# One core's 128 own tokens handled as two groups of 64, with the expert gathers of the first group issued during the token mixer of the second

### Which function is being tuned?

```python
h = rmsnorm(x, g_pre_mix) * (1.0 + scale1) + shift1          # scale, shift, gate: silu(c) @ w_ada + b_ada
proj = h @ w_in                                               # q, k, v of both attentions, indexer, two gates
y_sb = stick_breaking_attention(q_sb, k_sb, v_sb) @ w_up_sb   # 8 heads, strictly causal
y_sa = dsa_attention(q_sa, k_sa, v_sa, q_ix, k_ix, w_ix) @ w_up_sa   # best 256 causal keys of each query
y = (sigmoid(gate_sb) * y_sb + sigmoid(gate_sa) * y_sa) @ w_out
x = x + gate1 * rmsnorm(y, g_post_mix)
h = rmsnorm(x, g_pre_ffn) * (1.0 + scale2) + shift2
q = (h @ w_query).reshape(n_tok, 8, 2, 128)                   # PEER: 8 heads, two halves
s = einsum('nhpd,hpkd->nhpk', q, sub_keys)                    # 128 keys each, best 16 x 16, best 16 of the pairs
act = softmax(top_s) * gelu(einsum('cd,chkd->chk', h, expert_in[eid]))
y = einsum('chk,chkd->cd', act, expert_out[eid])              # 8 x 16 experts of each token
x = x + gate2 * rmsnorm(y, g_post_ffn)
```

### What does the change do?

Own tokens 0 to 63 of a core (positions 0 to 511) become group 0, the other 64 group 1. Group 0 needs the keys and values of the first 512 tokens only, so the kernel does the first half of the small, key and value projections, attention, projections, norms and routing for group 0, and then the same for group 1 with the second half of the projections. Own tokens that were on 128 partitions are now on 64; where two things can share an instruction, they are put on the two halves (two attention heads, two column halves of a projection, two expert heads). A gather tile still has 128 rows of 8 KB, now pick k of heads c and c+4 for 64 tokens, and there are still 128 tiles, 64 for each group. The factor matrix is one operation of VectorE on 128x64 in place of 128x128 and adds the two heads, so that a product of TensorE with it gives 64 rows of output. The weights for small, key, value, up, out and query projections and the expert keys are used in both groups; all of them are loaded twice. While group 1 is in the mixer, the tiles of group 0 are worked off at fixed places in each engine's program (`BEFORE`, in tiles done). Group 0 has 6 row buffers, group 1 has 12. ScalarE loads the table of exp and ln again after a gelu. The buffers' places are shared out anew.

```diff
-ROWBUFS = 11
+G = OWN // 2
+GT = NT // 2
+PAIRS = NHEAD // 2
+RPG = PH // 2
+TILES = RPG * PK
...
+LOADS = {"ada0": ("ring0", 1), "ada1": ("ring1", 1), "ada2": ("ring2", 1), "qix": ("ring0", 2), "qsb": ("ring1", 2),
+         "qsa": ("ring2", 2), "small0": ("ring0", 3), "ksb0": ("ring1", 3), "gate0": ("ring2", 3), "gate1": ("ring0", 4),
+         "gate2": ("ring2", 4), "gate3": ("ring0", 5), "vsb0": ("ring1", 4), "up00": ("ring1", 5), "up10": ("ring2", 5),
+         "out00": ("ring0", 6), "out10": ("h_first", 1), "q00": ("ring1", 6), "q20": ("ring2", 6), "q10": ("ring0", 7),
+         "q30": ("ring1", 7),
+         "small1": ("ring0", 8), "ksb1": ("ring1", 8), "vsb1": ("ring0", 9), "up01": ("ring1", 9), "up11": ("ring0", 10),
+         "out01": ("kv_first", 1), "out11": ("ring1", 10), "q01": ("kv_last", 1), "q21": ("ring0", 11),
+         "q11": ("kv_first", 2), "q31": ("ring1", 11)}
...
+BEFORE = {"small": (3, 4, 6, 7), "turn": 8, "ksb": (9, 15, 17, 19), "index": (9, 10, 10, 11, 11, 12, 12, 13),
+          "vsb": (21, 23, 25, 27), "sb": (29, 31, 33, 35, 37, 39, 41, 43), "sa": (45, 46, 47, 48), "sa_tail": 49,
+          "up": (50, 51), "merge": 52, "out": (53, 54), "norm": 55, "query": (56, 57, 58, 59)}
+BEST_AT = 13
+ROUTE_AT = (0, 0, 4, 33, 57, 66, 76, 90)
+STORE_AT = 72
+LAG_ACT, LAG_PE = 1, 2
...
+FIRST_SLOTS = 6
+SECOND_ORDER = (6, 7, 4, 5, 8, 9, 0, 1, 10, 11, 2, 3)
+def slot_of(j):
+    return j % FIRST_SLOTS if j < TILES else SECOND_ORDER[(j - TILES) % len(SECOND_ORDER)]
...
+           "pair": (a % G == b % G) * 1.0}
...
         @block.tensor
+            def tiles_to(count):
+                while weighed[0] < count:
+                    j = weighed[0]
+                    pe.wait_ge(sem("diag_done"), j + 1)
+                    for v in range(2):
+                        last = pe.matmul(ps[of_side(v), Y_BANK[j // TILES], :], diag[j % DIAGS],
+                                         rows[slot_of(j)][:, D + v * HALF:D + (v + 1) * HALF], start=(j % TILES == 0),
+                                         stop=(j % TILES == TILES - 1), skip_group_check=True)
+                    last.then_inc(sem("y_done"), 1)
+                    weighed[0] += 1
+            def catch_up(s, at):
+                if s:
+                    tiles_to(at - LAG_PE)
...
+            def sb_scores(s, n):
+                i = sb_step(s, n)
+                tile, w_q, q0 = columns(s, n)
...
+            def sum_pair(i):
+                pe.wait_ge(sem("squared"), i + 1)
+                pe.matmul(ps[:, 5 if i < 4 else 6, 0:1], pair, norm[i][:, 0:1], start=True, stop=True).then_inc(sem("pair_summed"), 1)
...
+            def queries(s, c):
+                    for r in range(2):
+                        for k in range(KC):
+                            at = (c % 2 * 2 + r) * P
+                            last = pe.matmul(ps[:, 4 + c % 2, (2 * u + r) * G:(2 * u + r + 1) * G], w[:, k, at:at + P], h2T(k),
+                                             start=(k == 0), stop=(k == KC - 1))
...
+            after_attention(0)
+            for t in range(GT, NT):
+                catch_up(1, BEFORE["small"][t - GT])
+                small_tile(t)
+            catch_up(1, BEFORE["turn"])
+            turn_keys(1)
+            for j in range(4):
+                catch_up(1, BEFORE["ksb"][j])
+                sb_keys(1, j)
...
         @block.scalar
+            def tiles_to(count):
+                while weighed[0] < count:
+                    j = weighed[0]
+                    act.wait_ge(sem("dot_done"), j + 1)
+                    act.activation(gelus[:, j:j + 1], dots[:, j:j + 1], ACT.Gelu).then_inc(sem("gelu_done"), 1)
+                    weighed[0] += 1
+                    other_set[0] = True
+            def log_exp_set():
+                if other_set[0]:
+                    load_act_set(nc, act, NATURAL_LOG_EXP)
+                    other_set[0] = False
...
         @block.vector
-                dve.tensor_scalar(diag[j % DIAGS], ident, gelus[:, j:j + 1], gates[:, j:j + 1], ALU.mult,
-                                  ALU.mult).then_inc(sem("diag_done"), 1)
+                dve.tensor_scalar(diag[j % DIAGS], pair[:, 0:G], gelus[:, j:j + 1], gates[:, j:j + 1], ALU.mult,
+                                  ALU.mult).then_inc(sem("diag_done"), 1)
+            def tiles_to(count):
+                while weighed[0] < count:
+                    j = weighed[0]
+                    slot = slot_of(j)
+                    dve.wait_ge(sem(f"row_in{slot}"), 16 * (len(uses_before(j)) + 1))
+                    in_row = rows[slot][:, 0:D]
+                    dve.tensor_tensor_reduce(in_row, in_row, h2d[j // TILES], 1.0, 0.0, ALU.mult, ALU.add,
+                                             dots[:, j:j + 1]).then_inc(sem("dot_done"), 1)
+                    if j:
+                        weigh(j - 1)
+                    weighed[0] += 1
...
+            def best(s, rounds):
+                who, wide = of_side(s), slice(0, (s + 1) * HALF)
+                for _ in range(rounds):
+                    order(dve.max(top8[who, :], work[who, wide]))
+                    order(dve.match_replace(work[who, wide], top8[who, :], work[who, wide], TAKEN))
...
+            route(0, 0)
+            keep_double(0)
+            route(0, 1)
+            tiles_to(ROUTE_AT[2])
+            route(0, 2)
+            tiles_to(BEFORE["turn"])
+            turn_small(1)
+            tiles_to(BEFORE["ksb"][0])
+            keep_sa_keys(1)
+            zero_failures(1)
+            for h in range(NHEAD):
+                tiles_to(BEFORE["index"][h])
+                add_index_part(1, h)
+            dve.wait_ge(sem("score_added"), 2 * NHEAD)
+            for r in range(TOPK // 8):
+                tiles_to(BEST_AT + r)
+                for n in range(NT):
+                    if BEST_AT + r == BEFORE["sb"][n]:
+                        failures(1, n)
+                    if BEST_AT + r == BEFORE["sb"][n] + 1 and n + 1 < NT:
+                        add_failures(1, n)
+                if BEST_AT + r == ROUTE_AT[3]:
+                    route(0, 3)
+                best(1, 1)
+            mask_rest(1)
+            smallest(1, 0)
+            for i in range(PAIRS):
+                tiles_to(BEFORE["sa"][i])
+                if i + 1 < PAIRS:
+                    smallest(1, i + 1)
+                scale_prob(1, i)
+                keep_turned(i)
+            tiles_to(BEFORE["sa_tail"])
+            keep_sa_output(1)
+            after_attention(1)
+            tiles_to(BEFORE["query"][0])
+            keep_double(1)
+            tiles_to(ROUTE_AT[RPG])
+            route(1, 0)
+            for c in range(1, RPG):
+                if ROUTE_AT[RPG + c] > STORE_AT and weighed[0] < STORE_AT:
+                    tiles_to(STORE_AT)
+                    add_normed(4, 0, bank(7), y1[1], 3, "out_ready")
+                tiles_to(ROUTE_AT[RPG + c])
+                route(1, c)
+            tiles_to(2 * TILES)
+            weigh(2 * TILES - 1)
+            add_normed(5, 1, bank(0), y1[1], 3, "out_ready")
...
         @block.gpsimd
+            for j in range(2 * TILES):
+                s, at = divmod(j, TILES)
+                c = at // PK
+                if at == 0:
+                    pool.wait_ge(sem("eid_ready"), (RPG + 1) * s + 1)
+                elif at == PK // 2 or at % PK == 0:
+                    pool.wait_ge(sem("eid_ready"), (RPG + 1) * s + 2 + c)
+                slot, before = slot_of(j), uses_before(j)
+                if before:
+                    pool.wait_ge(sem("y_done"), before[-1] + 1)
+                elif slot in (2, 3):
+                    pool.wait_ge(sem("out_done"), 2)
+                elif slot in (4, 5):
+                    pool.wait_ge(sem("q_done"), 2)
+                elif slot in (6, 7):
+                    pool.wait_ge(sem("sa_done"), 2 * PAIRS)
+                elif slot in (8, 9):
+                    pool.wait_ge(sem("q_done"), RPG + 2)
+                elif slot in (10, 11):
+                    pool.wait_ge(sem("q_done"), 2 * RPG)
+                pool.indirect_dma_start(rows[slot], None, I["experts"],
+                                        bass.IndirectOffsetOnAxis(ap=eid[:, j:j + 1], axis=0)).then_inc(
+                    sem(f"row_in{slot}"), 16)
```

More of the change, by code:

```diff
@@ L179, in hybrid_block @@
[L179 to L186, removed]
@@ new lines, in sb_keys @@
+            def sb_keys(s, j):
+                loaded(pe, f"ksb{s}")
+                w = weights_of(f"ksb{s}", KC)
+                if s == 0 and j == 0:
+                    pe.wait_ge(sem("qixT_ready"), 1)
+                if j == 2:
+                    pe.wait_ge(sem("kT_act"), s + 1)
+                if j == 3:
+                    pe.wait_ge(sem("ksb_read"), 4 * s + 1)
+                for k in range(KC):
+                    last = pe.matmul(bank(KSB_BANK[j]), w[:, k, j * P:(j + 1) * P], h_half(s, k), start=(k == 0), stop=(k == KC - 1))
+                last.then_inc(sem("ksb_done"), 1)
```

(90 more changed lines are left out.)

1573 lines of the change are left out of this document (812 added, 761 removed).

### What does the profiler show before the change?

The page is one execution under the profiler, slowest core; times in us unless marked ns, Lnnn a source line. Parts: engine busy times, 40 slices in busy tenths (PEclk is TensorE's granted clock), DMA queues, the critical chain, the costliest instruction groups (busy, mean ns, idle before and its releaser), DMA issues.

```text
span 790.9 us, 6495 instructions; the slowest of 8 cores (787.4 to 790.9 us)
## 1 busy us (share of the span) xinstructions
PE 630.4 (80%) x2196; PEld 321.3 (41%) x2196; DVE 505.4 (64%) x1069; ACT 173.2 (22%) x399; POOL 173.3 (22%) x167
## 2 busy tenths in 40 slices
PE   3799998999999999999667686686764857648665
PEld 3745654444444476546443332333322323213221
DVE  6516765999997554224694674946749567585444
ACT  1327513101021376403120110201102010010002
POOL 0100000000000112000615334153341533515400
PEclk9999999999999999999889999899997997979999
DMA  8999474215914630187799999999999999999994
GB/s 262 330 340 320 163 266 159 106 54 188 308 61 141 206 107 1 54 266 266 246 335 341 341 341 328 341 340 347 326 340 338 341 339 336 336 336 337 341 340 150
DMA packets 28691, 206.09 MB, mean 261 GB/s; under 512 B 3697, under 2 KB 3697, under 8 KB 7153
## 3 DMA queue, kind: packets, MB, share of 16 engines
q0 software_dynamic: 21312, 153.63, 56.9%
q1 hardware_dynamic: 7344, 52.04, 20.0%
q10 hardware_dynamic: 2, 0.02, 0.0%
HBM read 205.14 MB, written 0.52 MB: 260 GB/s over the span
## 4 chain that ended last, share of the span: by engine, by line
PE 51%; DMA 29%; DVE 11%; issue 4%; ACT 3%; POOL 1%; SPq 0%; DVEq 0%; ACTq 0%
DMA kv_room<-in_experts,eid 12%; PE ps L706 12%; DMA h_room<-in_experts,eid 11%; PE ps L415 7%; PE ps L517 7%; PE ps L386 6%; PE ps L439 3%; DMA ring<-in_w_ada_cols 3%; DMA ada_room<-in_experts,eid 3%; PE ps L613 2%; PE ps L636 2%; PE ps L525 1%; PE ps L463 1%; PE ps L498 1%; PE ps L528 1%
## 5 line engine op out<-in xcount | busy, mean ns | idle before, releaser
L706 PE MATMUL ps<-kv_room,h_room 128*128 128x512 f32 x232 | 114.4, 627 | 46.2 <-DVE h_room L1282 46.2
L706 PE MATMUL ps<-h_room 128*128 128x512 f32 x192 | 100.3, 662 | 61.3 <-DVE h_room L1282 61.3
L1289 DVE CUSTOM_DVE_ANT_0 kv_room<-kv_room,later 128x1024 f32<-128x1024 f32 x58 | 71.0, 1225 | 60.1 <-DMA kv_room<-in_experts,eid 59.9
L939 ACT ACTIVATE h_room<-h_room 128x1 f32<-128x1 f32 x128 | 26.0, 203 | 306.0 <-DVE h_room L1289 306.0
L1289 DVE CUSTOM_DVE_ANT_0 h_room<-h_room,later 128x1024 f32<-128x1024 f32 x48 | 58.8, 1225 | 51.9 <-DMA h_room<-in_experts,eid 51.8
L706 PEld LDWEIGHTS ps<-kv_room,h_room 128*128 128x128 f32 x232 | 43.0, 197 | 115.3 <-DVE h_room L1282 74.5
L1349 POOL DMA_INDIRECT kv_room<-in_experts,eid x58 | 69.2, 1194 | 88.6 <-PE ps L706 85.4
L1349 POOL DMA_INDIRECT h_room<-in_experts,eid x48 | 54.2, 1130 | 153.7 <-PE ps L706 101.9
L706 PEld LDWEIGHTS ps<-h_room 128*128 128x128 f32 x192 | 37.2, 208 | 120.5 <-DVE h_room L1282 85.1
L1055 DVE SCALAR_TENSOR_TENSOR ada_row<-ada_room,small_sb,ada_row 128x512 f32<-128x512 f32 x64 | 48.1, 752 | 14.4 <-DMA ada_room<-in_w_ada_rest 12.0
L1306 POOL DMA_DIRECT2D ada_room<-in_w_ada_rest x16 | 8.7, 545 | 221.3 <-DVE ada_row L1055 160.3
(11 more groups left out here) (212 smaller groups left out, 812.2 us busy)
## 6 DMA issues: line engine op xcount, KB each, us to landing
ada_room<-in_w_ada_rest POOLq DMA_DIRECT2D x16, 1024.0 KB, 6.0
ring<-in_w_gate SPq DMA_DIRECT2D x4, 2048.0 KB, 11.8
ring<-in_w_ada_cols SPq DMA_DIRECT2D x3, 2048.0 KB, 18.5
ring<-in_w_query SPq DMA_DIRECT2D x3, 2048.0 KB, 12.9
h_room<-in_xT SPq DMA_DIRECT2D x16, 256.0 KB, 18.2
ring<-in_w_up SPq DMA_DIRECT2D x2, 2048.0 KB, 12.9
ring<-in_w_out SPq DMA_DIRECT2D x2, 2048.0 KB, 9.9
ring<-in_w_qix SPq DMA_DIRECT2D x2, 1024.0 KB, 25.3
```

Of the source, the lines that this page charges most:

```text
L706: last = pe.matmul(bank(half), diag[j % DIAGS], rows[j % ROWBUFS][:, D + half * HALF:D + (half + 1) * HALF], start=(j == 0), stop=(j == NP ...
L939: act.activation(gelus[:, j:j + 1], dots[:, j:j + 1], ACT.Gelu).then_inc(sem("gelu_done"), 1)
L1289: dve.tensor_tensor_reduce(in_row, in_row, h2, 1.0, 0.0, ALU.mult, ALU.add, dots[:, j:j + 1]).then_inc(sem("dot_done"), 1)
```

### What were the times without the change?

| what | value |
| --- | --- |
| median time of 3 runs | 820.6 us (820.36 to 821.8) |
| span of the profiled execution, slowest core | 790.9 us (the 8 cores: 787.4 to 790.9) |
| busy: TensorE, VectorE, ScalarE | 80%, 64%, 22% of the span |
| moved by DMA | 206.09 MB, mean 261 GB/s |
| DMA rate from 400 to 700 us | 337 to 339 GB/s, DMA engines 99% busy |
| DMA rate from 280 to 320 us | 28 GB/s |
| first gather issued | 376.94 us |

### What did the forecast say?

The old kernel was taken as DMA-bound from its first gather, the new second mixer as VectorE-bound. 275 + 293 + 200 + 13.5 = 781.5 us of span, plus 29.7 us outside it, gave 811 us, range 781 to 842 us.

### What happened to the run time?

Change in run time: +16.8%.

The changed kernel takes 959.5 us (956.4 to 970.3, 6 runs) against 820.5 us (819.4 to 821.9, 6 runs): a ratio of 1.168 (1.1645 to 1.1716), slower by 139 us. The kernel before has two levels of its own, 792 us where no core shows a lowered clock in the mixer and about 820 us where some do; its profile shown ahead of the prediction is of the first level, the comparison of the second.

The account below looks back on a forecast made before the run.

Parts of the forecast that it names:

- The first gather at about 275 us: Stage before group 0's first gather: halved picking, indexer, attention, up and out take 102 us off the old 376.9 us.
- VectorE, not DMA, sets the second mixer, 293 us from first gather to first gather: Group 1's mixer: VectorE's work plus serial chains take 293 us, longer than group 0's gathers, so DMA idles at its end.
- Its sum of VectorE's work, 242 us: Second mixer: VectorE busy 242 us with tiles 74 us, picking 78 us, and scores, attention, routers and norms some 90 us.
- 200 us and 13.5 us from the first gather of group 1 to the end: Last stage: group 1's 64 gather tiles at 3.13 us each take 200 us, then 13.5 us from last landing to span end.
- The time exceeds the span by 29.7 us: Whole kernel: measured time was taken to exceed the profiled span by 29.7 us, added to a span of 781.5 us.
- The way to the other side: Second mixer: engines' fixed orders make each wait for others' tiles and table loads; 320 us there, time 838 us.
- 74 us for the tiles: VectorE in the second mixer: 57 dot products and factor matrices of group 0's tiles at about 1.3 us each.

### Why the change made the kernel slower, and where the prediction failed

The main cause: the mixer of the second 64 tokens takes too long to pay for what it hides. In the changed kernel the first gather of group 0 is issued at 318.9 us, the first of group 1 at 740.4 us, and from there to the end it is 216.3 us (64 tiles of gathers and the last norm). To end where the kernel before does, at 820.5 us, the middle stage would have to take 282 us (820.5 less 2.8 us outside the span, 318.9 and 216.3). It takes 421.5 us, 139 us more, which is the whole loss. With the tiles of group 0 kept out of this stage, the first picks of group 1 (the rows that its gathers fetch) were still ready only 302 us after the first gather. So even tiles that cost nothing would have left the kernel 20 us slower.

The other 119 us have three parts:

- *The tiles, about 74 us, or 1.4 us for each of 54.* From the first gather to the picks it was 298.7 us without them (median of the eight cores, at a granted clock of 0.95 to 1.00 in the projections of group 1) and 372.6 us with them, on the four cores at 0.96.
- *The clock, about 20 us.* The other four cores of the same execution were at 0.77 there and needed 393 to 400 us for the same. They set the kernel's time: their spans were 950.5 to 956.7 us, those of the four at 0.96 906.8 to 933.8 us. Half a chunk of the value projection took 8.62 us on the first and 7.08 us on the others.
- *The queue of gathers, 24.8 us.* The picks of group 1 were ready at 715.7 us and its first gather was issued at 740.4 us. GpSimd issues gathers in the order of the program. The last four of group 0 (at 710.5, 719.8, 729.1 and 738.5 us) each waited for a buffer that a tile product of TensorE frees, and TensorE has these products in its own order between the query products of group 1. Seven of the eight cores show 24.7 or 24.8 us, one 22.7 us. No run changed this order, so what another would give back is open.

Halving the tokens does not halve the mixer. Key and value projections split fairly between the groups (90 us for the second without tiles), but the second group still has 8 attention steps (75 us), sparse attention (33 us), and up, out, norms and router (46 us), and the rest of group 0's query products stand ahead of it (56 us, at a granted clock of 0.50). A query product set of 2 heads for 64 tokens takes 7.3 us at the full clock and there are 8 of them, where the kernel before has 3.7 to 3.8 us for each of 8 heads of 128 tokens: twice the work of loading weights into the array for the same result.

The steps of the prediction:

- *The first gather at about 275 us.* It came at 318.9 us, 44 us late. The last piece of the modulation sum waited 11.6 us for its transfer and ended at 232.7 us; the attention of group 0 then took 44 us, its up and out projections and norm 21 us, and the first query product 13.9 us, at the lower level of the clock (0.50 is 1.2 GHz, 1.00 is 2.4 GHz). The prediction took a lump off the old time and had no term for the clock, which was 0.78 from 60 to 233 us. In the kernel before, a clock of 0.81 alone put the first gather 27 us later.
- *VectorE, not DMA, sets the second mixer, 293 us from first gather to first gather.* This is the step that failed. Its sum of VectorE's work, 242 us, was near (258 us measured), but TensorE, for which it had no sum, was busy for 331 us. It then added only 51 us for all chains and waits. With 31 of the 32 picking rounds left out, 76 us less for VectorE, the kernel took 925.8 us, only 34 us less. With short dot products it took 927.7 us, 32 us less for about 57 us of work. A part of both gains is a higher clock: at a like clock the picks came 17 and 12 us sooner. In the dense projections of group 1 TensorE is busy nearly all the time (86 of 90 us without tiles); in the attention steps neither engine is (47 us and 62 us of 75), and the chain of waits goes from one to the other. So the terms of one engine cannot be summed alone. The miss is 128.5 us.
- *Late loads were not a term.* With five of the weight loads left out, it took 929.0 us, 30 us less. Two of those five stand on the chain of waits of the changed kernel, with 15.9 us for a query chunk and 19.2 us for an out chunk: each can only start when the products before it have left its buffer. At a like clock the picks came 8 us sooner, so the loads are worth 8 to 30 us.
- *200 us and 13.5 us from the first gather of group 1 to the end.* 216.3 us, 3 us more.
- *The time exceeds the span by 29.7 us.* Wrong: it exceeds it by 3 us. The profile of before came from an execution at full clock. In another execution of the same kernel, a core at a granted clock of 0.81 in the mixer issued its first gather at 403.0 us and one at 1.00 at 376.0 us, and their spans were 817.0 and 789.2 us.
- *The way to the other side*, fixed orders that make engines wait for each other's tiles, at 838 us, named a true mechanism and was too small. The 24.8 us in which group 1's gathers wait behind group 0's are a fixed order of this kind and near the 27 us allowed for it. But the forecast stage of 293 us held 74 us for the tiles and so 219 us for the rest, and the rest took 302 us. That is the larger miss; the tiles took about the 74 us.

The sum: 811 + 44 + 128.5 + 3 - 27 = 959.5 us.

The clock is a second cause, smaller and partly shown. The best evidence is the one execution above, with four cores at 0.77 and four at 0.96. With zero weights in the mixer, in place of random ones, the time was 938.8 us, 21 us less, and the granted clock in the first mixer (60 to 160 us) 0.91 to 0.97 for 0.78 to 0.82. But with random weights the same stretch had 0.89 to 0.92 when five loads were left out, so the zeros are not shown to have done it. With idle products of TensorE ahead of the stretches that ran at the lower level, the time was 939.9 us, 20 us less; there too the projections of group 1 ran at 0.93 to 0.96, and the picks came no sooner than on the changed kernel's cores at 0.96 (372.4 us against 372.6).
Left open: what the 1.4 us a tile are made of. VectorE's dot products are 12 us of the 74 at a like clock, and at most the 32 us by which their shortening lowered the time. TensorE's was not separated, since shorter tile products brought a lower clock with them (0.56 against 0.73 in the attention steps, 0.50 against 1.00 in the last query products of the profiled core) and 963.8 and 975.5 us.

### What carries over to other kernels?

Before splitting work to hide a transfer behind it, work out the longest stage that still pays (here 282 us) and sum each engine on it, not the one that was busiest before; then the serial chain, which here did not halve with the tokens. Follow what the end of the stage waits for in each engine's order: here data was ready 24.8 us before a queue in program order got to it. A product with half the columns but the same weights costs nearly the same here (114 ns a record with 64 columns, 119 ns with 128). Compare an edit with the original core by core at a like granted clock, or a change of the clock is taken for the edit's gain. Compare the granted clock of the profiled execution with those of the timed ones before a span is used as a baseline.

### What did the runs show of the hardware that was not expected?

- In one execution of the unchanged kernel some cores ran the mixer at a granted clock of 0.81 and others at 1.00. The first gather came 27 us later at 0.81, and the gather stage kept its length (414 us and 413 us to the end of the span).
- Shortening TensorE's work in the tiles did not shorten the kernel (963.8 and 975.5 us): the granted clock of the attention steps was 0.56 in place of 0.73, and on five of the eight cores the last three query products took 13.85 us in place of 7.29 us.
- 32 query products of 128x128 weights with 64 moving columns take 7.3 us in 64 records of TensorE, 114 ns each, at the full clock, and 13.9 us at half the clock. In the kernel before, 16 products with 128 columns take 3.81 us in 32 records, 119 ns each.
